# Products of the q, k, recurrent and gate columns made token-major on 512 columns and transposed

## The chip, the cores and the metric

One core of a Trainium2 chip runs the whole program. The metric is device time in microseconds (us), the median of a kernel's executions; the program is launched once. All values are float32.

## The reference

The input x has 256 tokens of 2048 features. Two layers of a first block are followed by a norm and four layers of a second block. The change touches the first block alone:

```python
def hybrid_layer(x, norm_g, w_in, i_bias, f_bias, qk_conv, head_norm_g,
                 lru_conv_w, lru_conv_b, w_a, b_a, w_x, b_x, lam, w_out):
    u = rms_norm(x, norm_g)
    p = u @ w_in
    qk, v, o, z_a, ig, fg, xb, z_b = jnp.split(p, SPLIT_AT, axis=-1)
    qk = jax.nn.silu(causal_dwconv(qk, qk_conv))
    q, k = jnp.split(qk, 2, axis=-1)
    ...
    y_a = h.astype(x.dtype) * jax.nn.silu(z_a)
    xc = causal_dwconv(xb, lru_conv_w) + lru_conv_b
    y_b = rg_lru(xc.astype(f32), w_a, b_a, w_x, b_x, lam).astype(x.dtype) * jax.nn.silu(z_b)
    return x + jnp.concatenate([y_a, y_b], axis=-1) @ w_out
```

The convolution runs over four tokens and is separate for each feature. rg_lru is a gated recurrence over the tokens, h = a h + u, with two gate products (w_a and w_x, 256x256 for each of 8 heads) on the convolved input.

## The kernel before, in words

**Products.** Each product with a weight matrix is cut into chunks of 512 output columns, and a chunk into 8 blocks of 256 input features (two k-tiles of 128). A DMA brings a block's weights (512 KB) into one of four ring buffers. ScalarE copies them into a rounded high part (`split`, L857), VectorE forms the low part as the difference (L1084), and TensorE multiplies three times, high by high, high by low, low by high (`split3`, L1503 to L1505). Activations lie feature-major, in high and low parts (u for the layer's input, y for what goes into the output product). The sum of a chunk is in one of two pairs of PSUM banks, "acc".

**Two forms.** A chunk of the form "tok" has the activations as the stationary operand and 512 weight columns moving: 12 matmuls of 512 columns for a block, and the result has tokens on the partitions (L1521 to L1524). A chunk of the form "feat" has the weights stationary and the 256 tokens moving: 24 matmuls of 256 columns, and the result has features on the partitions (L1526 to L1530). The names in the profile are alike for both (u_hi, weights_hi), the shape tells them apart: 128x512 or 128x256.

**What is done with a feat chunk.** Four kinds of it are in each layer of the first block: four of q and k ("cq"), four of the recurrent branch x ("cx") and four of its gate z ("zb"). VectorE multiplies the sum by the tokens' inverse root mean square, which lies along the free axis in rms_rows (RB), and writes XP (cq, cx: L1193 to L1201) or ZB (L1333 to L1338). For cq and cx the convolution follows on VectorE in two halves ("conv", r = 0 and 1, L1202 to L1221), then for cq a tanh and a product ("cqs"). For cx follow the two gate products on TensorE ("lgate", w = 0 and 1, L1601 to L1609), into the bank pair "tr", their tanh on ScalarE (L1001 to L1011), then "lru" on ScalarE (four tanh, four exp, a table load and a square root, L1012 to L1024), and "lri", "lra", "lrt" and "lrs" on VectorE, the last of which is the scan. "lrz" joins the gate: a tanh of ZB on ScalarE (L1025 to L1030), two products on VectorE (L1353 to L1357); "lry" writes the y parts.

**The order of work.** A plan (make_plan) numbers slots; most slots hold one block, and pieces are attached to slots by hand. Each engine walks through the slots in order: in slot n, ScalarE and VectorE first split block n+3, then do their part of the slot's pieces, those that empty "acc" first; TensorE multiplies block n, then does its part of the pieces. ScalarE's split of a block waits until the block three before it is done. So every engine has one queue in program order, and semaphores tie them.

For each layer the plan has four cq chunks, then four times v, o and z_a chunks with attention pieces, the x chunk of pair 0, four chunks of the output product, the z chunk of pair 0, and then for pairs 1, 2 and 3 the x chunk directly followed by the z chunk; then the rest of the output product. With h the first slot behind an x chunk of pairs 1 to 3, the pieces stand so: scaling h, conv h+1 and h+2, lgate h+4 and h+5, lru h+6, lri h+7, the end of the z chunk h+8, lra h+8, lrt h+9, lrs h+10, lrz h+12, lry h+13. For pair 0 lgate is in h+7 and h+8 and lru in h+9. "tr" is also used by the transposes of 128x128 tiles ("tp", "qt", L1547 to L1559); each user waits until the one before has been read (BANKS).

Of the kernel before, what the change touches and what calls it, by code (L numbers as in the profile page):

```python
# [20 lines left out]
ALU = mybir.AluOpType  # L21
# [3 lines left out]
P = 128  # L25
D = 2048
S = 256
# [66 lines left out]
class Piece:  # L94
# [33 lines left out]
    "wst": {"tr": "ws_out"},  # L128
# [98 lines left out]
def make_plan():  # L227
# [6 lines left out]
    def tiles(pieces, signal="tp_lo", where=(0, 2, 4, 6)):  # L234
        if signal == "tp_lo":
            return {i + h: (signal, p, h) for i, p in zip(where, pieces) for h in range(2)}
        return {i: (signal, p) for i, p in zip(where, pieces)}
# [41 lines left out]
    for l in range(2):  # L279
# [3 lines left out]
        for j in range(4):  # L283
            pl.chunk(("w_in", l, COL_QK + CH * j, 0), "feat", "u", "cq", need=tiles(xt) if j == 0 else None)
            for r in range(2):
                pl.piece(pl.here() + 1 + r, "conv", to="cq", r=r, l=l, taps=QC + 4 * j)
            pl.piece(pl.here() + 3, "cqs", j=j)
# [18 lines left out]
        def lru_in(p):  # L306
            pl.chunk(("w_in", l, COL_XB + CH * p, 0), "feat", "u", "cx")
            for r in range(2):
                pl.piece(pl.here() + 1 + r, "conv", to="cx", r=r, l=l, taps=LW + 4 * p, bias=LB + 4 * p)


            c = pl.here() + 1
            if p == 0:
                c += 3
            for w in range(2):
                pl.piece(c + 3 + w, "lgate", l=l, p=p, w=w)
            pl.piece(c + 5, "lru", l=l, p=p)
            pl.piece(c + 6, "lri", l=l, p=p)
            pl.piece(c + 7, "lra", l=l, p=p)
            pl.piece(c + 8, "lrt", l=l, p=p)  # L320
            pl.piece(c + 9, "lrs", l=l, p=p)

        def lru_gate(p):
            pl.chunk(("w_in", l, COL_ZB + CH * p, 0), "feat", "u", "zb")
            pl.piece(pl.here() + 4, "lrz", l=l, p=p)
            lr.append(pl.piece(pl.here() + 5, "lry", l=l, p=p))
# [152 lines left out]
def program(nc, A, out):  # L479
    pl = make_plan()  # L480
    V, SC_E, T, G = nc.vector, nc.scalar, nc.tensor, nc.gpsimd
    with ExitStack() as ctx:
# [8 lines left out]
        def sem(name):  # L491
            if name not in sems:
                sems[name] = ctx.enter_context(nc.semaphore(name))
            return sems[name]
# [35 lines left out]
        TZ = view(W, 0, 2, 512)  # L530
        SZ = view(W, 1024, 2, 512)
# [9 lines left out]
        ZB = view(W, 8464, 4, 256)  # L541
# [108 lines left out]
        def done(p):  # L650
            return p.chunk.done
# [199 lines left out]
        def _(act):  # L851
# [21 lines left out]
            for n in range(pl.here()):  # L873
# [8 lines left out]
                for p in pl.at[n]:  # L882
# [69 lines left out]
                    elif k == "tbias":  # L952
                        act.wait_ge(sem("tb_pe"), 1)
                        SC_E.activation(TBV[0:MH], NMB[0:MH, 0, 0:384], ACT.Copy).then_inc(sem("tb_out"), 1)
                    elif k == "cqs":
# [31 lines left out]
                    elif k == "gt":  # L987
# [3 lines left out]
                        wait(act, "ge_o", last.get("ge"))  # L991
                        for t in range(2):
                            i = tanh(TZ[:, t], acc(p)[:, t], scale=HALF["x"][:, t:t + 1])
# [31 lines left out]
                    elif k == "lrz":  # L1025
                        wait(act, "zb_out", last["zb"])
# [3 lines left out]
                        tanh(ZT, ZB, scale=0.5).then_inc(sem("lrz_t"), 1)  # L1030
# [21 lines left out]
                    elif k == "ge":  # L1052
                        act.wait_ge(sem("mm_done"), done(p))
                        wait(act, "rs_hr", last["rs"])
                        wait(act, "gt_out", last.get("gt"))
                        for t in range(2):
                            if p.n:
                                act.wait_ge(sem("ge_o"), 2 * p.n - 1 + t)
                            SC_E.activation(GX[t], acc(p)[:, t], ACT.Copy, scale=RSTD["x"][:, t:t + 1])
                            SC_E.activation(GT[t], acc(p)[:, t], ACT.Square, scale=RSTD["x"][:, t:t + 1]  # L1060
                                            ).then_inc(sem("ge_x"), 1)
# [11 lines left out]
        def _(dve):  # L1073
# [17 lines left out]
            for n in range(pl.here()):  # L1091
# [8 lines left out]
                for p in pl.at[n]:  # L1100
# [92 lines left out]
                    elif k in ("cq", "cx"):  # L1193
                        dve.wait_ge(sem("mm_done"), done(p))
                        wait(dve, "rx_out", last["rx"])
                        for t in range(2):
                            i = V.tensor_tensor(XP[:, 2 * t:2 * t + 2, 3:259],
                                                acc(p)[:, t].rearrange("p (a b) -> p a b", b=256),
                                                RB[:].unsqueeze(1).to_broadcast([P, 2, S]), ALU.mult)
                        i.then_inc(sem(k + "_x"), 1)  # L1200
                        wait(dve, k + "_x", p)  # L1201
                    elif k == "conv":  # L1202

# [129 lines left out]
                    elif k == "zb":  # L1333
                        dve.wait_ge(sem("mm_done"), done(p))
                        for t in range(2):
                            i = V.tensor_tensor(ZB[:, 2 * t:2 * t + 2], acc(p)[:, t].rearrange("p (a b) -> p a b", b=256),
                                                RB[:].unsqueeze(1).to_broadcast([P, 2, S]), ALU.mult)
                        i.then_inc(sem("zb_out"), 1)  # L1338
# [14 lines left out]
                    elif k == "lrz":  # L1353
                        wait(dve, "lrz_t", p)
                        wait(dve, "lr_out", last["lrs"])
                        step(stt(ZT, ZT, 1.0, ZB, ALU.add, ALU.mult))
# [143 lines left out]
        def _(pe):  # L1500
# [6 lines left out]
            for n in range(pl.here()):  # L1507
# [24 lines left out]
                for p in pl.at[n]:  # L1532
# [8 lines left out]
                    elif k == "params":  # L1541
# [4 lines left out]
                        T.transpose(TR[:, 1, 0:NPAR2], PR[0:NPAR2, 4], ID[0:NPAR2, 0:NPAR2]).then_inc(sem("par_pe"), 1)  # L1546
                    elif k in ("tp", "qt"):  # L1547
# [143 lines left out]
```

## Time and profile before

| | |
|---|---|
| median of 3 executions | 3349.76 us (3349.72 to 3349.78) |
| the profiled execution's own time | 3349.36 us |
| its span, first to last instruction | 3347.6 us |
| VectorE busy | 2083.1 us (62%) |
| ScalarE busy | 1609.0 us (48%) |
| TensorE busy | 3330.7 us (99%) |

Matmuls overlap in the records: each lasts longer than the distance to the next one's start, so the cost of a stream is read from starts, not from durations.

### The profile page before, as it was taken

What the parts mean: (1) busy time and instruction counts of PE and PEld (TensorE: products, weight loads), DVE (VectorE), ACT (ScalarE), POOL (GpSimd) and SP (SyncE); (2) the same over time, 40 slices, a digit from 0 to 9 for tenths busy, and PEclk for the clock granted to TensorE, in tenths of its full rate; (3) what the DMA queues carried; (4) which work ended last, traced back from release to release, by engine and by line L of the source; (5) the groups of instructions that cost most, each with busy time, mean ns of one, the idle gap of its engine ahead of it and who ended that gap; (6) DMA issues with size and microseconds to landing.
All of it is one profiled execution on the core that took longest, in us unless ns stands there. A gap on an engine that the chain in (4) does not pass through costs nothing.

```text
span 3347.6 us, 43698 instructions
## 1 busy us (share of the span) xinstructions
PE 3330.7 (99%) x17468; PEld 2854.1 (85%) x17468; DVE 2083.1 (62%) x2848; ACT 1609.0 (48%) x2160; POOL 173.5 (5%) x241
## 2 busy tenths in 40 slices
PE   8999999999999999999999999999999999999999
PEld 7899888899889888899988888888888877788887
DVE  5567555656767655656667655665655666657564
ACT  5543444445543444434555454454445454454543
POOL 2000000000000000000000000000000321200000
PEclk9999999999999999999999999999999999999999
DMA  8665666565555566565566555555655555565555
GB/s 267 209 196 167 199 182 181 188 185 170 180 181 177 186 185 182 176 202 171 176 194 223 174 192 181 162 168 182 183 187 180 168 170 163 170 209 190 170 183 170
DMA packets 314331, 617.59 MB, mean 184 GB/s; under 512 B 20940, under 2 KB 22804, under 8 KB 313744
## 3 DMA queue, kind: packets, MB, share of 16 engines
q1 hardware_dynamic: 301520, 581.05, 55.5%
q0 software_dynamic: 10336, 27.45, 2.6%
q10 hardware_dynamic: 2272, 6.30, 0.5%
q8 instruction: 138, 2.26, 0.3%
q14 instruction: 65, 0.53, 0.0%
HBM read 608.10 MB, written 6.62 MB: 184 GB/s over the span
## 4 chain that ended last, share of the span: by engine, by line
PE 96%; DVE 2%; ACT 1%; issue 0%; POOL 0%; DMA 0%; SPq 0%; DVEq 0%; ACTq 0%
PE acc L1503 29%; PE acc L1505 29%; PE acc L1504 29%; PE tr L1556 2%; PE tr L1607 2%; PE nm L1643 1%; DVE work L1088 1%; DVE weights_lo L1084 1%; PE sc L1623 1%; PE tr L1632 0%; PE sc L1615 0%; ACT work L868 0%; ACT weights_hi L857 0%; PE nm L1623 0%; PE nm L1598 0%
## 5 line engine op out<-in xcount | busy, mean ns | idle before, releaser
L1084 DVE TENSOR_TENSOR weights_lo<-weights_raw,weights_hi 128x1024 fp32r<-128x1024 f32 x1104 | 1345.2, 1229 | 1026.2 <-ACT weights_hi L857 1021.9
L857 ACT ACTIVATE weights_hi<-weights_raw 128x1024 fp32r<-128x1024 f32 x1104 | 1163.2, 1059 | 1246.2 <-PE acc L1505 1151.0
L1503 PE MATMUL acc<-weights_hi,u_hi 128*128 128x512 f32 x2368 | 941.7, 398 | 2.0 <-DVE weights_lo L1084 1.9
L1505 PE MATMUL acc<-weights_hi,u_lo 128*128 128x512 f32 x2368 | 923.9, 390 | 0.0
L1504 PE MATMUL acc<-weights_lo,u_hi 128*128 128x512 f32 x2368 | 922.7, 390 | 0.0
L1503 PEld LDWEIGHTS acc<-weights_hi,u_hi 128*128 128x128 f32 x2368 | 444.9, 188 | 98.9 <-issue 9.0
L1505 PEld LDWEIGHTS acc<-weights_hi,u_lo 128*128 128x128 f32 x2368 | 444.5, 188 | 94.1
L1504 PEld LDWEIGHTS acc<-weights_lo,u_hi 128*128 128x128 f32 x2368 | 445.1, 188 | 88.5
L1503 PE MATMUL acc<-weights_hi,y_hi 128*128 128x512 f32 x1280 | 504.7, 394 | 3.8 <-DVE y_lo L1088 2.5
L1505 PE MATMUL acc<-weights_hi,y_lo 128*128 128x512 f32 x1280 | 499.2, 390 | 0.0
L1504 PE MATMUL acc<-weights_lo,y_hi 128*128 128x512 f32 x1280 | 499.0, 390 | 0.0
L1503 PE MATMUL acc<-u_hi,weights_hi 128*128 128x256 f32 x1536 | 438.9, 286 | 0.0
L1504 PE MATMUL acc<-u_lo,weights_hi 128*128 128x256 f32 x1536 | 434.6, 283 | 0.0
L1505 PE MATMUL acc<-u_hi,weights_lo 128*128 128x256 f32 x1536 | 434.6, 283 | 0.0
L1503 PEld LDWEIGHTS acc<-u_hi,weights_hi 128*128 128x128 f32 x1536 | 294.6, 192 | 1.0
L1504 PEld LDWEIGHTS acc<-u_lo,weights_hi 128*128 128x128 f32 x1536 | 294.7, 192 | 0.7
L1505 PEld LDWEIGHTS acc<-u_hi,weights_lo 128*128 128x128 f32 x1536 | 294.6, 192 | 0.0
L1503 PEld LDWEIGHTS acc<-weights_hi,y_hi 128*128 128x128 f32 x1280 | 240.8, 188 | 57.4 <-issue 5.1
L1505 PEld LDWEIGHTS acc<-weights_hi,y_lo 128*128 128x128 f32 x1280 | 240.7, 188 | 50.7
L1504 PEld LDWEIGHTS acc<-weights_lo,y_hi 128*128 128x128 f32 x1280 | 240.9, 188 | 48.2
L740 POOL TENSOR_TENSOR smalls<-smalls 128x8 f32<-128x8 f32 (+3 forms) x39 | 59.3, 1519 | 1796.3 <-DVE smalls L1155 673.8
L1088 DVE SCALAR_TENSOR_TENSOR work<-work 128x512 f32<-128x512 f32 (+4 forms) x93 | 81.2, 884 | 10.1 <-ACT work L1060 6.0
(252 smaller groups left out, 1966.4 us busy)
## 6 DMA issues: line engine op xcount, KB each, us to landing
weights_raw<-in_w_in_dram SPq DMA_DIRECT2D x384, 512.0 KB, 3.9
weights_raw<-in_w_out_dram SPq DMA_DIRECT2D x256, 512.0 KB, 4.1
weights_raw<-in_a_w_in_dram SPq DMA_DIRECT2D x176, 512.0 KB, 3.8
weights_raw<-in_b_w_in_dram SPq DMA_DIRECT2D x112, 512.0 KB, 3.8
weights_raw<-in_c_w_in_dram SPq DMA_DIRECT2D x112, 512.0 KB, 3.9
weights_raw<-in_w_mem_kv_dram SPq DMA_DIRECT2D x64, 512.0 KB, 4.5
kv_scratch<-work ACTq DMA_DIRECT2D x8, 512.0 KB, 4.6
qk_tiles<-in_w_a_dram POOLq DMA_DIRECT2D x8, 512.0 KB, 4.5
```

The lines of the kernel that those rows point to most:

```text
L740: G.tensor_tensor(dst, src, MH_[:, 0:src.shape[1]], ALU.pow).then_inc(sem(gives), 1)
L857: SC_E.activation(WH[:, b % RING], RAW[:, b % RING], ACT.Copy).then_inc(sem("hi_done"), 1)
L1084: V.tensor_tensor(WL[:, b % RING], RAW[:, b % RING], WH[:, b % RING].bitcast(F32), ALU.subtract).then_inc(sem("lo_done"), 1)
L1088: return V.scalar_tensor_tensor(out=dst, in0=a, scalar=scalar, in1=b, op0=op0, op1=op1)
L1503: T.matmul(dst, hi_l, hi_r, start=start, stop=False, **kw)
L1504: T.matmul(dst, hi_l, lo_r, start=False, stop=False, **kw)
L1505: return T.matmul(dst, lo_l, hi_r, start=False, stop=stop, **kw)
L1556: m = T.transpose(TR[:, j // 2, (j % 2) * 256 + t * P:(j % 2) * 256 + t * P + P], src[:, t, j * P:j * P + P], ID)
L1607: m = T.matmul(TR[:, h, 256 * jt:256 * jt + 256], WAX[:, p.w, 2 * h + it, jt * P:jt * P + P], CV[:, 2 * h + it], start=it == 0, stop=it == 1)
L1623: m = T.matmul(cs, QT[d0:d1, p.j, P * t:P * t + P], KTB[d0:d1, p.j, 0:nk], start=True, stop=True)
L1643: m = T.matmul(NMB[:, 0, P * t:P * t + P], PTB[:, P * blk:P * blk + P], vv[:, kt, P * p.j:P * p.j + P], start=e == 0, stop=e == len(terms) ...
```

## The change

The cq, cx and zb chunks become "tok". Their sums are scaled by ScalarE with the per-token scale (which is now one value per partition) into XT, a tile that shares its place with TZ of the gates. TensorE transposes the 2 x 4 tiles of 128x128 into "tr": piece "ct" for cq and cx, "cz" for zb, one slot behind the scaling. For cq and cx ScalarE copies "tr" into XP; conv, cqs move one slot later, and for pairs 1 to 3 also lgate, lru and the recurrence's pieces up to lrs. For zb the tanh (lrz on ScalarE) and the first product (lrz on VectorE) read "tr" directly, in two halves each, and "tr" is held until lrz is done. VectorE's scalings and ZB are gone. rms_rows is still made, for the gate logits of the attention.

```diff
--- before.py
+++ after.py
@@ -125,7 +125,7 @@
...
     "sv": {"sc": "sv_out", "nm": "sv_out"}, "params": {"tr": "par_out"}, "tbias": {"nm": "tb_out"},
-    "wst": {"tr": "ws_out"},
+    "wst": {"tr": "ws_out"}, "ct": {"tr": "ct_out"}, "cz": {"tr": "lrz_y"},
 }
@@ -281,10 +281,11 @@
...
         for j in range(4):
-            pl.chunk(("w_in", l, COL_QK + CH * j, 0), "feat", "u", "cq", need=tiles(xt) if j == 0 else None)
+            cq = pl.chunk(("w_in", l, COL_QK + CH * j, 0), "tok", "u", "cq", need=tiles(xt) if j == 0 else None)
+            pl.piece(pl.here() + 1, "ct", to="cq", at=cq)
             for r in range(2):
-                pl.piece(pl.here() + 1 + r, "conv", to="cq", r=r, l=l, taps=QC + 4 * j)
-            pl.piece(pl.here() + 3, "cqs", j=j)
+                pl.piece(pl.here() + 2 + r, "conv", to="cq", r=r, l=l, taps=QC + 4 * j)
+            pl.piece(pl.here() + 4, "cqs", j=j)
         pl.piece(base + 33, "gates_w", cols=16, weights=("w_in", l, COL_G))
@@ -304,14 +305,14 @@
...
         def lru_in(p):
-            pl.chunk(("w_in", l, COL_XB + CH * p, 0), "feat", "u", "cx")
+            cx = pl.chunk(("w_in", l, COL_XB + CH * p, 0), "tok", "u", "cx")
+            pl.piece(pl.here() + 1, "ct", to="cx", at=cx)
             for r in range(2):
-                pl.piece(pl.here() + 1 + r, "conv", to="cx", r=r, l=l, taps=LW + 4 * p, bias=LB + 4 * p)
+                pl.piece(pl.here() + 2 + r, "conv", to="cx", r=r, l=l, taps=LW + 4 * p, bias=LB + 4 * p)
 
...
             c = pl.here() + 1
-            if p == 0:
-                c += 3
+            c += 3 if p == 0 else 1
             for w in range(2):
@@ -321,7 +322,8 @@
...
         def lru_gate(p):
-            pl.chunk(("w_in", l, COL_ZB + CH * p, 0), "feat", "u", "zb")
+            zb = pl.chunk(("w_in", l, COL_ZB + CH * p, 0), "tok", "u", "zb")
+            pl.piece(pl.here() + 1, "cz", at=zb)
             pl.piece(pl.here() + 4, "lrz", l=l, p=p)
@@ -528,6 +530,7 @@
...
         TZ = view(W, 0, 2, 512)
+        XT = view(W, 0, 2, 512)
         SZ = view(W, 1024, 2, 512)
@@ -538,7 +541,6 @@
...
         CV = view(W, 7440, 4, 256)
-        ZB = view(W, 8464, 4, 256)
         TRB = view(W, 9488, 4, 256)
@@ -952,6 +954,26 @@
...
                         SC_E.activation(TBV[0:MH], NMB[0:MH, 0, 0:384], ACT.Copy).then_inc(sem("tb_out"), 1)
+                    elif k in ("cq", "cx", "zb"):
+                        act.wait_ge(sem("mm_done"), done(p))
+                        wait(act, "rs_hr", last["rs"])
+                        wait(act, "gt_out", last.get("gt"))
+                        wait(act, "ct_pe", last.get("ct"))
+                        wait(act, "cz_pe", last.get("cz"))
+                        for t in range(2):
+                            i = SC_E.activation(XT[:, t], acc(p)[:, t], ACT.Copy, scale=RSTD["x"][:, t:t + 1])
+                        i.then_inc(sem("zb_out" if k == "zb" else k + "_x"), 1)
+                    elif k == "ct":
+                        wait(act, "ct_pe", p)
+                        wait(act, "hn_red", last.get("hn"))
+
+                        for to in ("cq", "cx"):
+                            q = p.at.n if to == p.to else last[to].n + 1 if to in last else 0
+                            wait(act, to + "_c", q)
+                        for j in range(2):
+                            i = SC_E.activation(XP[:, 2 * j:2 * j + 2, 3:259], TR[:, j].rearrange("p (a b) -> p a b", b=256),
+                                                ACT.Copy)
+                        i.then_inc(sem("ct_out"), 1)
                     elif k == "cqs":
@@ -989,6 +1011,8 @@
...
                         wait(act, "ge_o", last.get("ge"))
+                        wait(act, "ct_pe", last.get("ct"))
+                        wait(act, "cz_pe", last.get("cz"))
                         for t in range(2):
@@ -1023,11 +1047,13 @@
...
                     elif k == "lrz":
-                        wait(act, "zb_out", last["zb"])
+                        wait(act, "cz_pe", p)
                         if p.n == 0:
...
                         wait(act, "yb_lo", last.get("lry"))
-                        tanh(ZT, ZB, scale=0.5).then_inc(sem("lrz_t"), 1)
+                        for j in range(2):
+                            i = tanh(ZT[:, 2 * j:2 * j + 2], TR[:, j].rearrange("p (a b) -> p a b", b=256), scale=0.5)
+                        i.then_inc(sem("lrz_t"), 1)
                     elif k == "lry":
@@ -1053,6 +1079,7 @@
...
                         wait(act, "gt_out", last.get("gt"))
+                        wait(act, "cz_pe", last.get("cz"))
                         for t in range(2):
@@ -1190,16 +1217,8 @@
...
                         i.then_inc(sem("hn_out"), 1)
-                    elif k in ("cq", "cx"):
-                        dve.wait_ge(sem("mm_done"), done(p))
-                        wait(dve, "rx_out", last["rx"])
-                        for t in range(2):
-                            i = V.tensor_tensor(XP[:, 2 * t:2 * t + 2, 3:259],
-                                                acc(p)[:, t].rearrange("p (a b) -> p a b", b=256),
-                                                RB[:].unsqueeze(1).to_broadcast([P, 2, S]), ALU.mult)
-                        i.then_inc(sem(k + "_x"), 1)
-                        wait(dve, k + "_x", p)
                     elif k == "conv":
+                        wait(dve, "ct_out", last["ct"])
 
@@ -1330,12 +1349,6 @@
...
                         i.then_inc(sem("mf_out"), 1)
-                    elif k == "zb":
-                        dve.wait_ge(sem("mm_done"), done(p))
-                        for t in range(2):
-                            i = V.tensor_tensor(ZB[:, 2 * t:2 * t + 2], acc(p)[:, t].rearrange("p (a b) -> p a b", b=256),
-                                                RB[:].unsqueeze(1).to_broadcast([P, 2, S]), ALU.mult)
-                        i.then_inc(sem("zb_out"), 1)
                     elif k == "lri":
@@ -1353,7 +1366,10 @@
...
                         wait(dve, "lr_out", last["lrs"])
-                        step(stt(ZT, ZT, 1.0, ZB, ALU.add, ALU.mult))
+                        for j in range(2):
+                            z = ZT[:, 2 * j:2 * j + 2]
+                            i = stt(z, z, 1.0, TR[:, j].rearrange("p (a b) -> p a b", b=256), ALU.add, ALU.mult)
+                        step(i)
                         stt(ZT, SQB, 0.25, ZT, ALU.mult, ALU.mult).then_inc(sem("lrz_y"), 1)
@@ -1544,6 +1560,13 @@
...
                         T.transpose(TR[:, 1, 0:NPAR2], PR[0:NPAR2, 4], ID[0:NPAR2, 0:NPAR2]).then_inc(sem("par_pe"), 1)
+                    elif k in ("ct", "cz"):
+                        wait(pe, "zb_out" if k == "cz" else p.to + "_x", p.at)
+                        for j in range(4):
+                            for t in range(2):
+                                m = T.transpose(TR[:, j // 2, (j % 2) * 256 + t * P:(j % 2) * 256 + t * P + P],
+                                                XT[:, t, j * P:j * P + P], ID)
+                        m.then_inc(sem(k + "_pe"), 1)
                     elif k in ("tp", "qt"):
```

## Rows read from the trace of the kernel before

**Rows 1.** The page: TensorE's busy time; the chain that ended last.

```profile
PE 3330.7 (99%) x17468; PEld 2854.1 (85%) x17468; DVE 2083.1 (62%) x2848; ACT 1609.0 (48%) x2160; POOL 173.5 (5%) x241
...
PE 96%; DVE 2%; ACT 1%; issue 0%; POOL 0%; DMA 0%; SPq 0%; DVEq 0%; ACTq 0%
```

**Rows 2.** Waits of TensorE: us in total, times, longest us.

```profile
PE acc L1503 <- DVE weights_lo L1084: 3.0, 7, 1.0
```

**Rows 3.** ScalarE's timeline (start us, us): tok, then feat blocks.

```profile
195.55 1.06 ACT L857 ACTIVATE weights_hi<-weights_raw 128x1024 fp32r<-128x1024 f32 x1 [1.66 <-PE acc L1505]
198.27 1.06 ACT L857 ACTIVATE weights_hi<-weights_raw 128x1024 fp32r<-128x1024 f32 x1 [1.66 <-PE acc L1505]
...
748.74 1.06 ACT L857 ACTIVATE weights_hi<-weights_raw 128x1024 fp32r<-128x1024 f32 x1 [1.82 <-PE acc L1505]
751.62 1.06 ACT L857 ACTIVATE weights_hi<-weights_raw 128x1024 fp32r<-128x1024 f32 x1 [1.82 <-PE acc L1505]
```

**Rows 4.** Timeline of TensorE, eight transposes between tok matmuls.

```profile
188.74 0.39 PE L1505 MATMUL acc<-weights_hi,y_lo 128*128 128x512 f32 x1
188.97 1.03 PE L1556 MATMUL tr<-constants_sb,x_rows 128*128 128x128 f32 x8
189.76 0.48 PE L1503 MATMUL acc<-weights_hi,y_hi 128*128 128x512 f32 x1
190.07 0.40 PE L1504 MATMUL acc<-weights_lo,y_hi 128*128 128x512 f32 x1
```

**Rows 5.** Groups by line: count, busy us, mean ns, idle us.

```profile
L1197 DVE TENSOR_TENSOR work<-acc,rms_rows 128x512 f32<-128x512 f32 x32 | 20.5, 683 | 0.0
```

**Rows 6.** Timelines around pair 0's recurrence; a pair of scalings.

```profile
630.09 3.62 PE L1607 MATMUL tr<-work,qk_tiles 128*128 128x256 f32 x16
...
636.28 0.39 PE L1503 MATMUL acc<-weights_hi,y_hi 128*128 128x512 f32 x1
...
642.46 3.88 ACT L857 ACTIVATE weights_hi<-weights_raw 128x1024 fp32r<-128x1024 f32 x4
...
199.24 1.25 ACT L947 ACTIVATE work<-acc,smalls 128x512 f32<-128x512 f32 x2
...
643.54 1.23 DVE L1084 TENSOR_TENSOR weights_lo<-weights_raw,weights_hi 128x1024 fp32r<-128x1024 f32 x1 [6.02 <-ACT weights_hi L857]
...
644.82 0.50 PE L1503 MATMUL acc<-weights_hi,y_hi 128*128 128x512 f32 x1 [0.22 <-DVE weights_lo L1084]
```

**Rows 7.** Timeline, TensorE behind transposes, ScalarE reading them.

```profile
186.13 0.48 PE L1503 MATMUL acc<-weights_hi,y_hi 128*128 128x512 f32 x1
...
186.41 1.27 ACT L935 ACTIVATE work<-tr,params_two 128x512 f32<-128x512 f32 x2 [2.47 <-PE tr L1556]
```

**Rows 8.** Timeline of pair 1, the convolution on VectorE and the gate product.

```profile
748.17 1.38 DVE L1215 TENSOR_SCALAR work<-work,params_one 128x256 f32<-128x256 f32 x4
...
751.29 1.22 DVE L1084 TENSOR_TENSOR weights_lo<-weights_raw,weights_hi 128x1024 fp32r<-128x1024 f32 x1
752.43 3.38 DVE L1088 SCALAR_TENSOR_TENSOR work<-work,params_one 128x256 f32<-128x256 f32 x8
...
757.12 0.38 PE L1607 MATMUL tr<-work,qk_tiles 128*128 128x256 f32 x1
```

**Rows 9.** Timeline of pair 0, end of the x chunk, ScalarE and VectorE.

```profile
601.27 1.06 ACT L857 ACTIVATE weights_hi<-weights_raw 128x1024 fp32r<-128x1024 f32 x1 [1.82 <-PE acc L1505]
...
605.40 1.28 DVE L1197 TENSOR_TENSOR work<-acc,rms_rows 128x512 f32<-128x512 f32 x2
```

**Rows 10.** Timeline of TensorE, at the start and behind its longest idle later.

```profile
12.10 0.63 PE L1503 MATMUL acc<-weights_hi,y_hi 128*128 128x512 f32 x1
12.53 0.63 PE L1504 MATMUL acc<-weights_lo,y_hi 128*128 128x512 f32 x1
...
1833.72 0.47 PE L1503 MATMUL acc<-weights_hi,u_hi 128*128 128x512 f32 x1 [0.99 <-DVE weights_lo L1084]
1834.03 0.40 PE L1504 MATMUL acc<-weights_lo,u_hi 128*128 128x512 f32 x1
```

## The prediction

> **What bounds the kernel now.** The page comes first: TensorE is busy in all of the span, and 96% of the chain that ended last is TensorE [rows 1]. So time is won or lost only where TensorE's own stream gets shorter, longer, or has to wait. Its waits are few: matmuls waited for VectorE's low weight parts 3.0 us in seven places, behind high parts that ScalarE had made late [rows 2]. VectorE and ScalarE have room on average, but each works its queue in order, and I read the timeline for what is queued ahead of each new step.
>
> **A. The products.** ScalarE's weight splits start 0.26 us after a block of two k-tiles ends, so their distance is the block's time: 2.72 us for a token-major block (195.55 to 198.27), 2.88 us for a feature-major one (748.74 to 751.62) [rows 3]. A block is 12 matmuls of 512 columns or 24 of 256: 227 and 120 ns from start to start. The change turns 24 chunks (four cq, four cx and four zb in each of two layers) of 8 blocks: 192 x 0.16 = 30.7 us less. The Trainium skill (TensorE: Matmul & The Clock Gate, section "Wait — 56ns, not 53.3ns?") gives a start-to-start of the columns at 2.4 GHz and about 2.5 ns more; by that a chunk would drop only from 20.97 to 20.71 us and all 24 by 6 us, so this part would win 25 us less. Both forms are measured here, and the measured 120 and 227 ns do not follow that rule.
>
> **B. The transposes.** Each chunk gets eight 128x128 transposes of fp32. Eight such stand in the stream of 512-column matmuls at 188.97: the next block starts 0.79 us later, and its second matmul comes 0.31 instead of 0.23 us after the first; from 188.74 to 190.07 it is 1.33 us where two steps of 227 ns were, so 0.88 us [rows 4]. 24 x 0.88 = 21.2 us more. A and B give -9.5 us.
>
> **Work that changes engine.** VectorE loses 32 scalings of 0.68 us and 16 of the same shape for z [rows 5], some 33 us; ScalarE gets 48 in their place and 32 reads of the transposes; the gate's tanh and its first product become two halves each. None of that is on TensorE, so as busy time it costs and wins nothing; the cover is TensorE's stream. What counts is when ScalarE and VectorE release the next step.
>
> **C. The gate's transposes behind the recurrence.** This is the term that decides. In pairs p = 1 to 3 the z chunk follows the x chunk at once. After the change the second gate product (lgate w=1) stands behind block h+6 (h is the first slot after the x chunk), the recurrence's ScalarE work (lru) in slot h+7, the z chunk ends at h+8, and cz is in slot h+9 on TensorE. But the scaling zb that cz waits for is now in ScalarE's queue, in slot h+8: behind lru and one split. Before, only VectorE's and ScalarE's own gate work waited for it, not TensorE. Pair 0 has today the same order of w=1, split, lru, split in a stream of 2.72-us blocks. There w=1 starts on TensorE at 630.09, and ScalarE begins the split after lru at 642.46, 12.37 us later. It takes 0.95 us (four in 3.88). The two scalings take 1.25 us (199.24), and TensorE starts about 0.05 us after what it waits for (644.77 to 644.82). So cz can start 12.37 + 0.95 + 1.25 + 0.05 = 14.62 us after w=1. TensorE gets there after w=1 and one block (636.28, 6.19 us after w=1) and two more of 2.72: 11.63 us. It waits 3.0 us, in six places: +17.9 us [rows 6]. Queued behind it are the product's next blocks; both other queues catch up meanwhile. Bounds: 2.4 and 3.6 us each (a split or a filler more or less on either side), 14 to 22 us.
>
> **D. The gate products behind the convolution.** Count from the end of the x chunk. ct starts after two blocks, at 5.44. A read of the transposes' bank starts 0.28 us after the block behind them (186.13 to 186.41) and two halves take 1.27 us, with the next ScalarE instruction able to start at about 1.18 [rows 7]. So ct on ScalarE begins at 5.44 + 0.79 + 0.28 = 6.5, the split behind it ends at 8.8, VectorE's low part of it takes 1.14, convolution half one 3.12, another low part 1.14, half two 3.38 [rows 8]: 17.6. TensorE reaches the first gate product after six blocks and the transposes: 6 x 2.72 + 0.88 = 17.2. It waits 0.4 us, six times: +2.6 us (bounds 0 and 5). Before, it stood at 757.12, after 755.81, the end of half two: no wait. For the q and k chunks no such product follows; the next low part is done at 18.7 and wanted at 19.9, so ct costs them nothing, and the margin is 1.2 us.
>
> **E. Small waits that go.** Waits of 3.0 us by rows 2 include those in the output product behind each layer's last pair, where 2.72-us blocks meet weights held up by the recurrence. A stall of 3 us just before lets VectorE catch up. I take -2 us, bounds 0 and -3.
>
> **F. Pair 0.** VectorE is behind there: the x scaling began 4.1 us after the split that marks the chunk's end (601.27, 605.40), and the low parts of a transposed tile came behind it [rows 9]. With the scaling gone those low parts (about 1.6 us) end some 6 to 7 us after the chunk, and ct wants their bank at 6.3. I take 0.2 us in each layer, +0.4 us (0 to 1.8).
>
> Other edits: the bank "tr" is held by cz until the gate product is formed, seven or so blocks before the next ct; rms_rows and its small matmuls stay for the gate logits; no DMA is added, and SP's and POOL's queues keep their order. Gate w products start one slot later, which is inside C. Nothing.
>
> **Sum.** -30.7 + 21.2 + 17.9 + 2.6 - 2 + 0.4 = +9.4 us on the profiled execution's 3349.36 us, which is 0.4 us under the median of 3349.76. I take half a microsecond off for small stalls inside the pairs that are not counted: 3358 us, +0.25%. What a measurement can tell is 0.2%, 6.7 us: 3343.1 and 3356.5 are the lines.
>
> **Rivals.**
> 1. Faster: ScalarE is not late at cz. If it took the z scaling when the chunk ended, TensorE would pass cz without a wait, and the sum would be -30.7 + 21.2 + 2.6 + 0.4 = -6.5 (E's waits stay); with ct's wait at half, which goes with an early ScalarE, and the uncounted half microsecond it is -8.3: 3341 us. Place: slot h+9 of pairs 1 to 3. The change is level at a wait of about 1.2 us each, and faster by what can be told only with next to none. For it: ScalarE is under half busy. Against: its queue is in order and pair 0 shows the distance of 12.37 us. Chance 0.14.
> 2. A backlog follows. A late ct or cz leaves ScalarE or VectorE behind in the next chunk; the margin was 1.2 us in the q and k chunks (D), where an overrun is paid 8 times. At 1 us for each, 3366 us. Against: VectorE loses 33 us of work. Chance 0.14.
> 3. The clock falls during the stall. At the start, after its waits, TensorE's 512-column matmuls came 0.43 us apart (12.10, 12.53): by that spacing the lower level, 1.2 GHz. After the longest idle inside the kernel, 0.99 us, the next matmul shows 0.40 us, where those at the lower level show 0.63 [rows 10]. The new idle is near 2.8 us. If each of six cost as the start did, eight steps of 0.20 us too long, it is +10 us: 3368 us. The Trainium skill (TensorE: Matmul & The Clock Gate, "What's actually happening") says that idle puts the array at 1.2 GHz and busy work releases it; no row here shows an idle of this length. Chance 0.08.
>
> **Numbers.** The forecast case has 0.64. Around its 3358 us the bounds of C, D and E give some 3350 to 3367, and about 7 in 10 of it lie above 3356.5: slower 0.45, same 0.19. Rivals 2 and 3 add 0.22 to slower; of rival 1, close to its line, 0.12 is faster and 0.02 the same. So faster 0.12, same 0.21, slower 0.67. The range 3348 to 3369 leaves out rival 1 and a little above.
>
> **What would show it.** 512-column blocks 2.72 us apart in all chunks; eight transposes and 0.88 us a chunk; six idles of some 2.8 us on TensorE ahead of the cz transposes, released by ScalarE's scaling; six short ones ahead of the gate products, released by VectorE's convolution; the late waits of the output product gone. I am wrong in A if blocks stay above 2.72 us, in C if cz starts right behind block h+9, and in rival 3's favour if matmuls behind a stall come 0.43 us apart.

## The result and the profile after

| | before | changed |
|---|---|---|
| median, us (6 executions each) | 3349.74 | 3364.60 (3364.06 to 3365.32) |
| ratio, 95% interval | | 1.0045 (1.0032 to 1.0058) |
| span of the profiled execution, us | 3347.6 | 3362.2 |

The change costs 14.9 us, clear of the spread of 1.3 us between executions. The page of the changed kernel, engines and chain, looks almost as before: TensorE is still 96% of the chain, VectorE is 27 us less busy and ScalarE 45 us more.

```profile
PE 3328.0 (99%) x15356; PEld 2756.5 (82%) x15356; DVE 2056.1 (61%) x2808; ACT 1654.3 (49%) x2248; POOL 173.8 (5%) x241
...
PE 96%; DVE 2%; ACT 1%; issue 0%; POOL 0%; DMA 0%; SPq 0%; DVEq 0%; ACTq 0%
```

What is new stands in TensorE's waits (us in total, times, longest), changed kernel:

```profile
PE tr L1567 <- ACT work L964: 17.5, 6, 2.9
...
PE acc L1519 <- DVE weights_lo L1111: 2.4, 4, 1.0
PE nm L1587 <- DVE work L1197: 0.7, 3, 0.3
```

L1567 are the new transposes, L964 is ScalarE's scaling: six waits, one for each pair 1 to 3 in two layers. The waits for low weights fell from seven to four [rows 2]. The last line is new in size: the small matmuls for rms_rows, which had one such wait of 0.2 us before. The lines left out are three waits of 2.6 to 2.8 us in the first 11 us, which the kernel before has too. ScalarE's queue ahead of one of them, in the timeline (start us, us) of pair 1:

```profile
767.21 1.57 ACT L870 ACTIVATE work<-tr,params_one 128x256 f32<-128x256 f32 x4 [3.71 <-PE tr L1630]
768.65 1.08 ACT L859 ACTIVATE weights_hi<-weights_raw 128x1024 fp32r<-128x1024 f32 x1
769.60 2.08 ACT L870 ACTIVATE work<-work,params_one 128x256 f32<-128x256 f32 x4
771.57 2.08 ACT L1045 ACTIVATE work<-work,lru_decay 128x256 f32<-128x256 f32 x4
773.67 1.28 ACT L1048 ACT_TABLE_LOAD   x1
774.96 1.06 ACT L1048 ACTIVATE work<-work 128x1024 f32<-128x1024 f32 x1
775.92 1.04 ACT L859 ACTIVATE weights_hi<-weights_raw 128x1024 fp32r<-128x1024 f32 x1
776.87 1.25 ACT L964 ACTIVATE work<-acc,smalls 128x512 f32<-128x512 f32 x2
```

Tanh of the gate product, a split, the recurrence's four operations, a split, and only then the scaling of the z chunk, though that chunk's last matmul had ended at 769.91. TensorE's own timeline there:

```profile
774.96 0.39 PE L1521 MATMUL acc<-weights_hi,u_lo 128*128 128x512 f32 x1
...
778.26 1.06 PE L1567 MATMUL tr<-constants_sb,work 128*128 128x128 f32 x8 [2.92 <-ACT work L964]
779.08 0.47 PE L1519 MATMUL acc<-weights_hi,u_hi 128*128 128x512 f32 x1
779.39 0.56 PE L1520 MATMUL acc<-weights_lo,u_hi 128*128 128x512 f32 x1
779.75 0.63 PE L1521 MATMUL acc<-weights_hi,u_lo 128*128 128x512 f32 x1
780.18 0.63 PE L1519 MATMUL acc<-weights_hi,u_hi 128*128 128x512 f32 x1
```

From 774.96 to 778.26 it is 3.30 us where 0.23 stands without a wait: 3.08 us lost. A little later the matmuls come 0.43 us apart and last 0.63 us, as at the kernel's start [rows 10]. The eight transposes right behind the wait still run at full pace. The granted clock says the same. In these rows stand the window, its length, busy time and count of TensorE, its weight loads, VectorE, ScalarE and GpSimd, then the granted clock (1.00 is 2.4 GHz, 0.50 is 1.2 GHz), the DMA share and GB/s:

```profile
778.26:779.40 1.14, 1.14 (x10) 1.10 (x11) 1.11 (x2) 1.14 (x2) 0.00 (x0) 1.00 0.21 27
779.50:782.80 3.30, 3.30 (x10) 2.53 (x9) 3.27 (x3) 0.51 (x1) 0.00 (x0) 0.50 0.74 215
```

So the clock fell when TensorE was at work again, more than a microsecond after its idle had ended. The stretches of 6 us behind the six waits:

```profile
778.00:784.00 6.00, 5.74 (x23) 4.75 (x24) 5.93 (x6) 2.26 (x4) 0.00 (x0) 0.72 0.61 178
835.00:841.00 6.00, 5.41 (x28) 4.67 (x29) 5.93 (x6) 3.41 (x4) 0.00 (x0) 1.00 0.61 173
891.00:897.00 6.00, 5.69 (x22) 4.78 (x23) 5.93 (x6) 2.25 (x4) 0.00 (x0) 0.72 0.51 176
1559.00:1565.00 6.00, 5.86 (x30) 5.04 (x31) 5.93 (x6) 2.96 (x3) 0.00 (x0) 1.00 0.61 177
1614.00:1620.00 6.00, 5.12 (x20) 4.30 (x21) 5.93 (x6) 2.62 (x4) 0.00 (x0) 0.72 0.58 161
1672.00:1678.00 6.00, 5.80 (x30) 4.98 (x31) 5.93 (x6) 3.01 (x4) 0.00 (x0) 1.00 0.52 175
```

In three of the six the granted clock is 0.72 on average, in three it stays 1.00. All six executions of the changed kernel show the same mean clock, 0.998, so the falls are no accident of the profiled one. What a fall costs can be read from the first gate products of pairs 1, 2 and 3. In the kernel before they start at 757.12 [rows 8] and at

```profile
810.27 3.61 PE L1607 MATMUL tr<-work,qk_tiles 128*128 128x256 f32 x16
863.41 3.61 PE L1607 MATMUL tr<-work,qk_tiles 128*128 128x256 f32 x16
```

and in the changed kernel at

```profile
757.24 3.69 PE L1630 MATMUL tr<-work,qk_tiles 128*128 128x256 f32 x16
814.58 3.69 PE L1630 MATMUL tr<-work,qk_tiles 128*128 128x256 f32 x16
870.32 3.69 PE L1630 MATMUL tr<-work,qk_tiles 128*128 128x256 f32 x16
```

From pair 1 to pair 2, with a fall, the changed kernel lost 4.2 us, and from pair 2 to pair 3, without one, 2.6. A fall costs 1.6 us, three of them 4.8.

The products did what was forecast. A token-major block of the q and k chunks takes 2.72 us by ScalarE's splits (changed kernel), and eight transposes stand in it as in [rows 4]:

```profile
230.20 1.06 ACT L859 ACTIVATE weights_hi<-weights_raw 128x1024 fp32r<-128x1024 f32 x1 [0.76 <-PE acc L1521]
232.92 1.06 ACT L859 ACTIVATE weights_hi<-weights_raw 128x1024 fp32r<-128x1024 f32 x1 [1.66 <-PE acc L1521]
```

```profile
226.10 0.39 PE L1521 MATMUL acc<-weights_hi,u_lo 128*128 128x512 f32 x1
226.33 1.04 PE L1567 MATMUL tr<-constants_sb,work 128*128 128x128 f32 x8
227.12 0.48 PE L1519 MATMUL acc<-weights_hi,u_hi 128*128 128x512 f32 x1
227.43 0.40 PE L1520 MATMUL acc<-weights_lo,u_hi 128*128 128x512 f32 x1
```

### The profile page after: what moved, and what is told of

Read it like the earlier page. It is cut to its first block, busy times and chain, and to the rows that moved or that the text cites. A ratio compares the mean times of both kernels' runs of the same rounds, so it can differ in the third digit from the quotient of the medians.

```text
span 3362.2 us, 39617 instructions
## 1 busy us (share of the span) xinstructions
PE 3328.0 (99%) x15356; PEld 2756.5 (82%) x15356; DVE 2056.1 (61%) x2808; ACT 1654.3 (49%) x2248; POOL 173.8 (5%) x241
## 4 chain that ended last, share of the span: by engine, by line
PE 96%; DVE 2%; ACT 1%; issue 0%; POOL 0%; DMA 0%; SPq 0%; DVEq 0%; ACTq 0%
PE acc L1519 29%; PE acc L1521 29%; PE acc L1520 29%; PE tr L1579 2%; PE tr L1630 2%; PE nm L1666 1%; PE tr L1567 1%; DVE work L1115 1%; DVE weights_lo L1111 1%; PE sc L1646 1%; ACT weights_hi L859 0%; PE tr L1655 0%; PE sc L1638 0%; PE nm L1646 0%; PE nm L1621 0%
## 5 line engine op out<-in xcount | busy, mean ns | idle before, releaser
L1519 PE MATMUL acc<-weights_hi,u_hi 128*128 128x512 f32 x3136 | 1247.3, 398 | 2.0 <-DVE weights_lo L1111 2.0
L1521 PE MATMUL acc<-weights_hi,u_lo 128*128 128x512 f32 x3136 | 1224.4, 390 | 0.0
L1520 PE MATMUL acc<-weights_lo,u_hi 128*128 128x512 f32 x3136 | 1223.0, 390 | 0.0
L1519 PEld LDWEIGHTS acc<-weights_hi,u_hi 128*128 128x128 f32 x3136 | 589.9, 188 | 128.5 <-issue 9.0
L1521 PEld LDWEIGHTS acc<-weights_hi,u_lo 128*128 128x128 f32 x3136 | 589.4, 188 | 124.6
L1520 PEld LDWEIGHTS acc<-weights_lo,u_hi 128*128 128x128 f32 x3136 | 590.2, 188 | 117.7
L1115 DVE SCALAR_TENSOR_TENSOR work<-work,params_one 128x256 f32<-128x256 f32 x192 | 80.2, 480 | 1.1
L898 ACT ACTIVATE work<-x_rows 128x512 f32<-128x512 f32 x64 | 40.6, 634 | 54.7 <-DVE x_rows L1382 51.1
L1115 DVE SCALAR_TENSOR_TENSOR work<-work,smalls 128x512 f32<-128x512 f32 (+1 forms) x96 | 59.8, 665 | 1.2
L1630 PE MATMUL tr<-work,qk_tiles 128*128 128x256 f32 x256 | 58.3, 381 | 0.5
```

Source lines behind the costliest of these rows:

```text
L898: i = SC_E.activation(JK, X[:, t, CH * p.j:CH * p.j + CH], ACT.Square, accum_out=SSQ[:, 4 * t + p.j:4 * t + p.j + 1])
L1115: return V.scalar_tensor_tensor(out=dst, in0=a, scalar=scalar, in1=b, op0=op0, op1=op1)
L1519: T.matmul(dst, hi_l, hi_r, start=start, stop=False, **kw)
L1520: T.matmul(dst, hi_l, lo_r, start=False, stop=False, **kw)
L1521: return T.matmul(dst, lo_l, hi_r, start=False, stop=stop, **kw)
L1630: m = T.matmul(TR[:, h, 256 * jt:256 * jt + 256], WAX[:, p.w, 2 * h + it, jt * P:jt * P + P], CV[:, 2 * h + it], start=it == 0, stop=it == 1)
```

## The experiments

My theory after the result: the products and transposes win some 9 us together, and the z chunk's transposes lose 23 by waiting for ScalarE (18.5) and by the clock after it (4.8). Rivals: the added work itself loses, or the lateness moves to another place when the wait is taken away. Line numbers in the rows below are those of each experiment's own kernel. The kernel before was measured again beside each group of runs, with medians of 3349.48 to 3350.36 us; ratios are to that median. So a difference below a microsecond between two runs says nothing.

**cz two slots later (e1_cz3).** The same work, only TensorE comes to it later.

```diff
-            pl.piece(pl.here() + 1, "cz", at=zb)
+            pl.piece(pl.here() + 3, "cz", at=zb)
```

> The changed kernel with one edit: the z chunk's transposes (cz) stand three slots behind the chunk instead of one; all else, lrz and lry too, stays. Theory (TensorE waits at cz for ScalarE's scaling behind the recurrence, and the clock falls after some of these waits): TensorE reaches cz 5.4 us later, 17.1 us after the second gate product, and the scaling is done at 14.7, so all six waits of 3.08 us go (18.5 us) and with them the three slow stretches (about 1.6 us each, 4.8 us): 3364.6 - 23.3 = 3341.3 us, 0.25% under the kernel before. Rival 1 (the loss is in the added transposes and drains themselves, wherever they stand): 3364 us. Rival 2 (the lateness only moves on, to lrz, to the next use of the bank or to the next chunk's weights): at least half of it stays, 3352 us or more, with new idles of TensorE ahead of the next ct or in the output product.

Measured 3343.64 us, ratio to before 0.9983 (0.9974 to 0.9992): 21.0 us less than the changed kernel, and now faster than before. The six long waits and the falls of the clock are gone. The forecast missed by 2.3 us, and TensorE's waits show where: low weights in ten places instead of four. The one of pair 1:

```profile
778.17 0.39 PE L1521 MATMUL acc<-weights_hi,u_lo 128*128 128x512 f32 x1
778.77 0.50 PE L1519 MATMUL acc<-weights_hi,u_hi 128*128 128x512 f32 x1 [0.22 <-DVE weights_lo L1111]
```

0.60 us instead of 0.23, six times 0.38: the second split that the recurrence holds up, as in pair 0 before [rows 6]. In the changed kernel the long wait had covered it.

**cz one slot earlier (e2_cz0).** The same line with `+ 0`.

> The changed kernel with cz in the slot of the scaling itself, one earlier. Theory: TensorE reaches cz one block (2.72 us) earlier and ScalarE is as late as before, so each of the six waits grows from 3.08 to 5.8 us: +16.3 us. If a longer idle makes the clock fall each time, six slow stretches instead of three: +4.8 us more, 3386 us in all; if the falls are independent of the length, three of them: 3381 us. Rival (the loss is in the added work): 3364 us.

Measured 3388.89 us in one execution, 24.3 us over the changed kernel. Each wait is now 5.79 us from start to start, 16.3 us more in all, as expected. The clock fell at all six, and for longer in five of them. At the first it fell while TensorE was still idle; the first line below lies inside that wait. The next two are the windows behind the first two waits:

```profile
775.80:778.30 2.50, 0.00 (x0) 0.00 (x0) 1.23 (x2) 2.50 (x5) 0.00 (x0) 0.50 0.01 3
...
778.00:786.00 8.00, 7.67 (x29) 6.57 (x30) 4.39 (x5) 2.20 (x3) 0.00 (x0) 0.72 0.47 133
838.00:846.00 8.00, 7.23 (x25) 6.13 (x26) 4.22 (x4) 2.43 (x4) 0.00 (x0) 0.63 0.45 133
```

The other four show 0.60 to 0.79; 0.79 over 8 us is as much lost clock as 0.72 over 6 us. What is left of the 24.3 us, 8.0, goes to the clock; it is a remainder and not a reading. The expectation had 4.8 there and came out 2.9 us low.

**cz two slots behind the chunk (e9_cz2).** The same line with `+ 2`.

> The changed kernel with cz two slots behind the chunk. Theory: TensorE comes to cz 14.35 us after the second gate product and the scaling is done at 14.7, so six waits of some 0.36 us stay; the waits of 0.38 us for weights that e1_cz3 showed behind the recurrence in pairs 1 to 3 are covered by them; no slow stretches: 3343.5 us, as e1_cz3. Rival (the position of cz costs by itself): between 3344 and 3364.

Measured 3342.83 us in one execution. Its waits of TensorE:

```profile
PE acc L1519 <- DVE weights_lo L1111: 2.4, 4, 1.0
PE tr L1567 <- ACT work L964: 1.2, 6, 0.2
```

Six waits at cz are left, each 0.36 us from start to start as expected, and the six for low weights are not there. With one line changed, the time goes 3388.9, 3364.6, 3342.8, 3343.6 us as cz stands 0, 1, 2 and 3 slots behind the chunk: it follows the wait, and with no long wait the position costs nothing that can be told (the last two differ by less than executions do).

**The scaling ahead of the recurrence (e3_lru8).** cz stays where the change has it.

```diff
-            pl.piece(c + 5, "lru", l=l, p=p)
+            pl.piece(c + 5 + (p > 0), "lru", l=l, p=p)
```

> The changed kernel with the recurrence's ScalarE work (lru) of pairs 1 to 3 one slot later, which puts it behind the scaling of the z chunk in ScalarE's queue; cz stays where the change has it. Theory: the scaling is then done about 8.6 us after the second gate product, before TensorE comes to cz at 11.63: no wait, no slow stretches, 3341 us, unless VectorE's part of the recurrence, now some 2 us later, holds up weights in the output product behind the last pair (up to 1 us in each layer: 3343 us). Rival (a queue of ScalarE is not what cz waits for): 3364 us.

Measured 3343.91 us, ratio 0.9984 (0.9975 to 0.9993). No wait at cz. Six waits of 0.29 to 0.38 us for low weights appear 17 us behind cz (in pair 1 at 793.20), where VectorE, which began the recurrence later, has not caught up. They were expected behind the last pair alone and came behind all. With e1_cz3 this shows from the other side that it is ScalarE's order: there TensorE came later, here ScalarE came earlier, and both give the same time.

**Gate products and recurrence one more slot later (e4_cz3c2).** On e1_cz3:

```diff
-            c += 3 if p == 0 else 1
+            c += 3 if p == 0 else 2
```

> As e1_cz3, and for pairs 1 to 3 the gate products and the recurrence's pieces stand one more slot later. Theory: the six waits of 0.24 us ahead of the first gate product go, 1.4 us less than e1_cz3: 3339.9 us. Rival (the recurrence is then late for lrz and lry, and its low parts hold up weights): as e1_cz3 or up to 3 us more, with idles released by VectorE's weights_lo.

Measured 3362.86 us, ratio 1.0039 (1.0026 to 1.0053): 19.2 us over e1_cz3, far more than the rival's 3. The short waits ahead of the gate product did go. But the scan and the gate's products now fall in one slot of VectorE's queue, ahead of the low weights for the next chunk's first block. VectorE, then TensorE, in e4_cz3c2:

```profile
790.31 2.43 DVE L1364 TENSOR_TENSOR_SCAN work<-work 128x256 f32<-128x256 f32 x4
792.84 1.28 DVE L1115 SCALAR_TENSOR_TENSOR work<-work,tr 128x512 f32<-128x512 f32 x2
794.16 1.23 DVE L1115 SCALAR_TENSOR_TENSOR work<-work 128x1024 f32<-128x1024 f32 x1
795.30 1.22 DVE L1111 TENSOR_TENSOR weights_lo<-weights_raw,weights_hi 128x1024 fp32r<-128x1024 f32 x1
```

```profile
794.06 0.39 PE L1521 MATMUL acc<-weights_hi,u_lo 128*128 128x512 f32 x1
796.66 0.47 PE L1519 MATMUL acc<-weights_hi,u_hi 128*128 128x512 f32 x1 [2.22 <-DVE weights_lo L1111]
```

2.2 to 2.4 us are lost in each of six places, and the clock fell behind two of them. The waits that e1_cz3 had are still there and longer, 0.5 to 0.6 us each. I had priced the slot that got free and not the slot that got full.

**The z part undone (e5_zfeat).** The z chunks are "feat" and scaled by VectorE as before the change, without cz; the q, k and x chunks and the slots stay as changed.

```diff
-            zb = pl.chunk(("w_in", l, COL_ZB + CH * p, 0), "tok", "u", "zb")
-            pl.piece(pl.here() + 1, "cz", at=zb)
+            pl.chunk(("w_in", l, COL_ZB + CH * p, 0), "feat", "u", "zb")
...
-                        wait(act, "cz_pe", p)
+                        wait(act, "zb_out", last["zb"])
```

> The changed kernel with the z part undone: the four z chunks of each layer are feature-major again, scaled by VectorE into ZB, no cz; q, k and x chunks stay as changed, the gate products and the recurrence stay one slot late. Theory (the loss came from the z part's wait alone, the products and transposes win 0.40 us for each chunk): from e1_cz3's 3343.6, eight chunks give back 1.28 - 0.88 = 0.40 us each (+3.2), and the six short waits for weights behind the recurrence (0.38 us each, 2.3 in all) go because feature-major blocks are longer: 3344.5 us, and no slow stretches. Rival (the ct transposes and drains of the q, k and x chunks lose by themselves, so that only 16 converted chunks leave most of the loss): over 3355 us.

Measured 3354.73 us, ratio 1.0013 (1.0004 to 1.0022): 10 us over the theory, and just under the rival's bound. TensorE's waits: low weights in 16 places, 9.4 us. From start to start the waits for low weights, six very short ones included, cost 13.3 us, where e1_cz3 has 5.3 and the theory had counted on 3.0; that is the 10 us. One of the places in pair 1, VectorE and TensorE of e5_zfeat:

```profile
778.97 1.22 DVE L1109 TENSOR_TENSOR weights_lo<-weights_raw,weights_hi 128x1024 fp32r<-128x1024 f32 x1 [6.02 <-ACT weights_hi L859]
780.12 1.28 DVE L1353 TENSOR_TENSOR work<-acc,rms_rows 128x512 f32<-128x512 f32 x2
781.31 1.22 DVE L1113 SCALAR_TENSOR_TENSOR work<-work 128x1024 f32<-128x1024 f32 x1
782.56 1.23 DVE L1109 TENSOR_TENSOR weights_lo<-weights_raw,weights_hi 128x1024 fp32r<-128x1024 f32 x1
```

```profile
782.88 0.39 PE L1522 MATMUL acc<-weights_hi,u_lo 128*128 128x512 f32 x1
783.84 0.50 PE L1520 MATMUL acc<-weights_hi,u_hi 128*128 128x512 f32 x1 [0.57 <-DVE weights_lo L1109]
```

The blocks behind the z chunk belong to the next x chunk, which is token-major and so faster, the recurrence stands a slot later, and VectorE again has the scaling (L1353) between two low parts. I had counted with feature-major blocks there. By its time alone the run doesn't decide between theory and rival; by its waits, the 10 us were lost to late weights and not to transposes. That the q and k chunks win by themselves is read directly: ScalarE's reads of the transposes come at 227.40, 250.05 and 272.72 in the changed kernel, 22.7 us apart, where VectorE's scalings came at 224.32, 247.37 and 270.40, 23.0 us apart. It is 0.39 us for each chunk, transposes paid.

**Transposes twice (e6_double).** On e1_cz3, each transpose issued two times in a row.

```diff
-                                m = T.transpose(TR[:, j // 2, (j % 2) * 256 + t * P:(j % 2) * 256 + t * P + P],
-                                                XT[:, t, j * P:j * P + P], ID)
+                                for _ in range(2):
+                                    m = T.transpose(TR[:, j // 2, (j % 2) * 256 + t * P:(j % 2) * 256 + t * P + P],
+                                                    XT[:, t, j * P:j * P + P], ID)
```

> e1_cz3 with every transpose of ct and cz issued twice (16 for a chunk instead of 8; the result is the same). Theory: transposes run at 109 ns from start to start in TensorE's stream and nothing hides them, so 24 x 8 x 0.109 = 20.9 us more than e1_cz3: 3364.5 us. Rival (part of the transposes stands in time that TensorE would wait anyway, or their cost is in the switch between the two kinds of instructions): less than 12 us more.

Measured 3365.58 us in one execution, 21.9 us over e1_cz3: nothing hides a transpose, and eight cost 0.9 us. In the first q chunk 16 of them now stand in 1.66 us (226.94 to 228.60) where eight took 0.79.

**The recurrence cut in two on ScalarE (e7_split_lru).** On e1_cz3; exp and square root become a piece of their own, and the z scaling is sorted behind it.

```diff
             pl.piece(c + 5, "lru", l=l, p=p)
+            pl.piece(c + 6, "lrv", l=l, p=p)
...
                         i.then_inc(sem("lr_th"), 1)
+                    elif k == "lrv":
                         for f in range(4):
...
-            here.sort(key=lambda p: p.kind not in EMPTIED)
+            here.sort(key=lambda p: p.kind not in EMPTIED or p.kind == "zb")
```

> e1_cz3 with two edits of ScalarE's order: the recurrence's exp and square root stand one slot behind its tanh, so that a split of weights comes between them, and the z scaling comes behind them in its slot. Theory: the eight waits of 0.38 us for the low weights behind the recurrence (six in pairs 1 to 3, two in pair 0) go, 3.0 us less than e1_cz3: 3340.6 us. Rival (the recurrence's VectorE steps come later by the split and hold up the next chunk, as in e4_cz3c2): 3344 us or more, with waits for weights_lo elsewhere.

Measured 3340.24 us, ratio 0.9971 (0.9960 to 0.9982), 3.4 us less than e1_cz3 and the fastest of all. Eight waits are gone; the two left in this list stand in the second block.

```profile
PE acc L1521 <- DVE weights_lo L1113: 2.0, 2, 1.0
```

**The same cut in the kernel before (e8_before_split).** The first of the two edits alone, without the change.

> The kernel before, with e7_split_lru's first edit: the exp and square root of the recurrence one slot behind its tanh. Theory: the waits for low weights behind the recurrence go (0.49 us in each layer's pair 0, about 1.1 us in the output product behind each last pair, some 0.2 us in the pairs between), 4 us in all: 3346 us. So of e7's gain of 9.3 us about 4 are this edit's and some 6 the change's products. Rival (they are not released by ScalarE's late splits): 3349.5 us, and all of e7's gain is the change's.

Measured 3345.46 us, ratio 0.9987 (0.9978 to 0.9996). Against the kernel before as measured beside them, e7_split_lru is 10.1 us faster and this run 4.0. So some 4 us belong to the cut. The rest, 5 to 6 us (5.2 between the two medians, 5.7 between the profiled spans), is what the token-major products bring to a kernel with the cut, once cz and the z scaling stand where e7_split_lru has them.

## Why the prediction came out as it did

The time lay inside the range, and slower was the likeliest case, by the mechanism named in C. It was 6.6 us over the forecast of 3358, mostly by a rival that came true in half its places. The upper part of the likeliest case, up to 3367, was there for longer waits at cz and at the gate products; those came out within 0.1 us of the forecast or shorter, and the clock filled the room instead. That the likeliest case still covers the time is luck in that part.

- **A and B** (-9.5 us together): right, though 24 x 0.88 is 21.1 and not 21.2. Measured 0.39 us a chunk, -9.4 us in 24; blocks of 2.72 us; the transposes 0.88 us, and 0.9 by e6_double. The rule of the Trainium skill for the distance of matmuls (TensorE: Matmul & The Clock Gate, section "Wait — 56ns, not 53.3ns?"), about 2.5 ns over the columns' time, does not hold for these products: the trace disagrees, as it did before.
- **C** (+17.9 us): right in place, cause and nearly in size, 6 x 3.08 = 18.5 us. Moving either side takes it away (e1_cz3, e3_lru8), and moving cz forward by a block adds a block (e2_cz0).
- **D** (+2.6 us): right in place, too large; six times the 0.4 us of its own working is 2.4. The last matmul ahead and the product start at 756.78 and 757.24, so the wait is 0.24 us instead of 0.4, 1.4 us in all; ScalarE's two reads of the transposes take 1.09 us here, not 1.27. The 16 matmuls behind each wait take 0.08 us longer (3.69 against 3.61), which makes it 1.9. The profile names no releaser, but the convolution ends at 757.15, just before:

```profile
753.77 3.38 DVE L1115 SCALAR_TENSOR_TENSOR work<-work,params_one 128x256 f32<-128x256 f32 x8
```

- **E** (-2 us): right. The waits in the output product behind the last pairs are gone, 1.1 us in each layer (the late starts at 884.55, 890.54 and 896.41 of the kernel before).
- **F** (+0.4 us): as forecast, 0.19 us in each layer (pair 0's ct starts at 605.30, 0.42 us after the matmul ahead of it).
- **Left out**: TensorE's small matmuls for rms_rows wait 0.16 us longer than before in each layer, 0.3 us in all. The prediction put them at nothing, as they stay. That the shorter blocks ahead of them are the reason fits, but no run shows it.
- **Rival 3, the clock**, with a chance of 0.08: it happened, at three of six waits and with 1.6 us each, +4.8 us. The forecast's failed step is here: I left the clock out of the likeliest case, since an idle of 0.99 us had done nothing, but no row had an idle near 2.9 us. Its price from the kernel's start, eight steps of 0.20 us, was right. The trace agrees with the Trainium skill (TensorE: Matmul & The Clock Gate, section "What's actually happening"), that idle lowers the clock to 1.2 GHz and busy work gives it back, with the addition that an idle of this length does it only sometimes, and here after the idle had ended.
- **Rivals 1 and 2:** no early ScalarE, and no backlog in the q and k chunks. The backlog exists a slot further on, where e4_cz3c2 and e5_zfeat found it.

The terms as measured give -9.4 + 18.5 + 1.9 - 2.2 + 0.4 + 0.3 + 4.8 = 14.3 us against 14.6 in the spans.

Open: why the clock falls behind some of six equal waits and not behind others. I tried the length of the wait, and no other cause. The six waits are equal to 0.01 us, so their length does not decide it.

## What to carry to other kernels

When a step moves to an engine with room, read what stands ahead of it in that engine's queue at that place, and ask who waits for it now: the scaling was late before as well (in pair 1 VectorE began it only at 780.42), but TensorE did not wait for it. Place the consumer where the in-order producer is done; one number in the plan made 21 us of difference here (e1_cz3). A slot's contents on the engine that makes the next weights are a budget of its own, and moving a chain of steps by one slot to save 0.24 us cost 2.2 to 2.4 in the slot that it filled.

## What the runs showed of the hardware

- The clock falls after an idle that the matmul records put at 2.92 us, in three of six cases, and stays low long enough to cost 1.6 us. With idles of 5.6 us (e2_cz0) it fell in six of six; after 2.1 to 2.2 us (e4_cz3c2) in two of six; after 0.99 us and less never. So a wait of TensorE of 2 to 3 us can cost half as much again as it lasts, or more.
- The fall need not come in the idle. At all three falls of the changed kernel the granted clock is still 1.00 for the first 0.7 us of work behind the wait (in pair 1 for 1.14 us) and only then 0.50; at the first wait of e2_cz0 it is 0.50 while TensorE is still idle.
- 256 columns cost 120 ns and 512 columns 227 ns from start to start in these fp32r products: 13 ns over what the columns take at 2.4 GHz (107 and 213), so two halves pay it twice.
- A 128x128 transpose of fp32 between such matmuls takes 109 ns from start to start, and eight with the two steps around them 0.88 us (e6_double: nothing hides them).
